# Raw buffers between the tokens, a fifth buffer for high halves, and outputs of the linear attention in pairs of heads

## The chip, the cores and the metric

One Trainium2 chip, 8 cores. Every core computes one block of 128 of the 1024 tokens, and no core talks to another. The metric is the device time in microseconds of the slowest core.

## What is computed

One layer of an encoder on x (1024 tokens x 1024 channels), all in float32: a norm modulated by c, one input projection, three token mixers on its parts, a gated merge, an output projection, and a gated feed-forward part. The reference, cut to what matters:

```python
mod = silu(c) @ w_ada + b_ada                      # shift1, scale1, gate1, shift2, scale2, gate2
h = rmsnorm(x, norm1_w) * (1 + scale1) + shift1
p = h @ w_in       # na_q,k,v; gla_q,k,v,g,lr; hg_q,f,i,g; gates
o_na = neighborhood_attention(na_q, na_k, na_v, na_rpb)      # 8 heads of 64, window 8 x 16, bias
o_gla = gla_branch(...)                            # 4 heads, key 64, value 128, both directions
o_hg = hgrn2_branch(...)                           # 4 heads, key 128, value 128, both directions
merged = g_na * (o_na @ w_proj_na) + g_gla * (o_gla @ w_proj_gla) + g_hg * (o_hg @ w_proj_hgrn)
x = x + gate1 * (merged @ w_out)
h = rmsnorm(x, norm2_w) * (1 + scale2) + shift2
x = x + gate2 * ((silu(h @ w_ffn_gate) * (h @ w_ffn_up)) @ w_ffn_down)
return rmsnorm(x, final_norm_w)
```

## The kernel before

The work is a fixed list of 79 pieces (PIECES, L55). A piece is what one block of weights (128 x 2048 floats, 1 MB, a few are smaller) is used for; it has one to eight units, each of which fills a PSUM bank. All engines walk the list in order. Numbers used later: 10 is P_GV1, 11 to 13 the own queries of the linear attentions, 14 and 15 the attention's keys (P_NK), 16 and 17 its values (P_NV; 17 is LAST_HS, the last to read the normed tokens of other blocks), 18 and 19 its queries (P_NQ), 20 to 23 P_G, 24 to 35 P_GATE, 36 to 41 P_PR (branch projections), 42 to 45 P_OUT, 46 to 67 P_UP, 68 to 78 P_DN.

A product is made exact enough by splitting both sides: HI is the weight rounded to fp32r (high_part on ScalarE, L931, timed at L942), LO the rest of it, written over the raw block (low_part on VectorE, L538, timed at L544), and TensorE adds HI x high, LO x high and HI x low of the tokens (split_product, 24 matmuls of 256 columns a unit; L601). A few pieces (RAW_ONLY) are used unsplit, the four P_OUT and the first P_UP among them.

Loads. SyncE issues all loads from one queue in the order of STREAM (L104), which holds the 79 pieces and 24 blocks of w_ada ("ada"). A planner (L117 to L148) hands each load the slot that comes free first: 4 slots of RING, and from certain pieces on further ones in memory that is no longer used (JOINS, L116: two each of spread, keys, na, bias, gates). A slot's load waits until the piece that had it before is done (BEFORE); the first load of a further slot waits for what frees it (L480 to L489). A spread slot lies in strips of 256 columns between the tokens that the core still needs (HS, two times 8 rows of 1024 tokens; the core's own block is block 3). Eight blocks of bias (BIAS, 320 KB each) are loaded with pieces 21 to 24, two with each; a small store of the gates' rows precedes piece 26 and waits for GT, and two loads of these rows precede piece 29.

Order on ScalarE and VectorE. SPLIT_AT[n] is the piece after or in which HI of piece n is made, LOW_AT[n] (L171) that of LO. In the pieces of CRITICAL (L201: 18 to 29, 32, 34, 36 to 45), the loop at a piece's head takes only what lies at most high_ahead or low_ahead (L204, L213) pieces ahead; the loop at its end takes all that is due.

Attention. NA_AT is 20. In steps 20 to 27 head k = p - 20 goes: TensorE makes the scores in PG (L775); VectorE's attend (L1501) adds the bias and takes the maximum (L1509); ScalarE's attend (L1124) takes the exponential (L1129); VectorE's normalise (L1514) scales the row (L1518, L1519); one step later TensorE transposes it (L718), and after every second head multiplies with the values (L785). On VectorE a step is attend(k), then the LO that are due, then normalise(k). On ScalarE, step 20 is the evacuation, NQ, attend(0) with HI of piece 22 in it, GT, then HI that are due. At step 26 and at the end of step 29 VectorE also has head_gates (L1494), the second of which waits for ScalarE's sigmoids. Step 32 transposes O (OTH, OTL).

Outputs of the linear attentions (outputs, L752): 8 heads, each with A x VO and two products with the states of both directions. HEADS gives heads 0 to 3 all 128 rows, heads 4 to 7 rows 0 to 63 or 64 to 127 in turn; head_cols gives heads 4, 5, 6, 7 columns 256, 768, 384 and 896 of PM, which is two PSUM banks of 512. The scores of a level (L748) run the same eight heads with one product each.

After the projections (merge, L1531, whose results mt0 and mt1 are transposed for P_OUT): residual (L1543) of the four output pieces, where VectorE first makes LO of pieces 47 and 48; then the second norm, with RDIAG (L1638) as the factor of TensorE's transposes (L918).

## Time and profile before

| what | us |
| --- | --- |
| median of 2 runs | 564.42 (563.71 to 565.12) |
| the profiled execution, its own time | 563.54 |
| its span on the slowest core, core 1 | 561.8 (all cores: 559.9 to 561.8) |

The profile is of one execution on the slowest core. Times in it are microseconds from the start of the span. PE is TensorE's matmul, PEld its weight load, DVE VectorE, ACT ScalarE, SP SyncE. A row of the timeline has start, duration, engine, line, operation, what it writes and reads, its form, how many were merged, and in brackets the idle time of the engine ahead of it with what ended it. A matmul's duration reaches beyond the start of the next; the distance between starts is what one costs.

### The profile page before, as it was taken

The page shows a single profiled execution, that of the slowest core. Times are in us where ns is not written, and L with a number is a line of the kernel's source. Part 1 is how long each engine was busy: PE and PEld are TensorE (multiplying, and loading weights), DVE is VectorE, ACT ScalarE, POOL GpSimd, SP SyncE. Part 2 cuts the span into 40 slices and gives each one's busy share as a digit, 9 for nine tenths or more (in the row PEclk, how much of TensorE's full clock was granted, in tenths as well). Part 3 has the DMA queues.
Part 4 walks back from the last instruction along what each step waited for, and adds up shares of the span by engine and source line. Part 5 has one row for each costly group of instructions (what it writes and reads, how often), then busy time and mean ns, then how long its engine had stood idle before and what let it go on. Part 6 is the DMA issues. An engine that isn't in the chain of part 4 may idle for free.

```text
span 561.8 us, 9273 instructions; the slowest of 8 cores (559.9 to 561.8 us)
## 1 busy us (share of the span) xinstructions
PE 539.2 (96%) x3700; PEld 472.1 (84%) x3700; DVE 407.0 (72%) x633; ACT 318.1 (57%) x412; POOL 15.2 (3%) x18
## 2 busy tenths in 40 slices
PE   4998999999999999999999999999999999999994
PEld 1286899888876898899999999787997889999883
DVE  3286765898776665688577854877689568999883
ACT  5533453433325553765645336876995368888851
POOL 0000000000000000001122100000000000000000
PEclk9999999999999999999999999999999999999998
DMA  8987795611330424505312129999899999999950
GB/s 238 335 277 248 218 298 197 218 66 58 112 130 23 152 112 155 207 14 170 141 76 76 62 88 269 328 320 322 301 317 312 343 307 339 337 342 316 335 197 37
DMA packets 21938, 117.88 MB, mean 210 GB/s; under 512 B 2168, under 2 KB 6664, under 8 KB 9096
## 3 DMA queue, kind: packets, MB, share of 16 engines
q1 hardware_dynamic: 21896, 117.30, 62.8%
q8 instruction: 29, 0.48, 0.3%
q14 instruction: 13, 0.11, 0.1%
HBM read 116.76 MB, written 0.53 MB: 209 GB/s over the span
## 4 chain that ended last, share of the span: by engine, by line
PE 81%; DVE 6%; ACT 6%; DMA 5%; issue 2%; SPq 0%; ACTq 0%; DVEq 0%
PE BANK L601 58%; PE PG L704 5%; DMA XT<-in_xt 3%; PE PG L731 2%; PE PM L718 2%; ACT HI L942 2%; DMA RAW<-in_stream 2%; PE PG L748 2%; PE PG L775 2%; PE BANK L660 1%; DVE XT L1323 1%; PE BANK L678 1%; DVE LO L544 1%; PE PG L797 1%; PE BANK L833 1%
## 5 line engine op out<-in xcount | busy, mean ns | idle before, releaser
L544 DVE TENSOR_TENSOR LO<-RAW,HI 128x2048 fp32r<-128x2048 f32 x72 | 162.0, 2258 | 19.3 <-ACT HI L942 18.1
L601 PE MATMUL BANK<-HI,HS 128*128 128x256 f32 x880 | 162.1, 286 | 1.6 <-DVE LO L544 1.2
L942 ACT ACTIVATE HI<-RAW 128x2048 fp32r<-128x2048 f32 x72 | 136.1, 1894 | 24.6 <-DMA RAW<-in_stream 18.2
L601 PEld LDWEIGHTS BANK<-HI,HS 128*128 128x128 f32 x880 | 137.0, 192 | 4.8 <-issue 2.4
L601 PE MATMUL BANK<-LO,HS 128*128 128x256 f32 x440 | 124.4, 283 | 0.0
L601 PE MATMUL BANK<-HS,HI 128*128 128x512 f32 (+1 forms) x384 | 110.8, 366 | 0.0
L601 PEld LDWEIGHTS BANK<-LO,HS 128*128 128x128 f32 x440 | 84.3, 192 | 0.0
L601 PEld LDWEIGHTS BANK<-HS,HI 128*128 128x128 f32 x384 | 69.7, 188 | 10.3 <-issue 0.2
L601 PE MATMUL BANK<-HS,LO 128*128 128x512 f32 (+1 forms) x192 | 69.6, 362 | 0.0
L1292 DVE CUSTOM_DVE_ANT_0 RAW<-RAW,CB 128x1024 f32<-128x1024 f32 x36 | 44.1, 1225 | 27.8 <-DMA RAW<-in_stream 26.8
L601 PE MATMUL BANK<-HI,H2H 128*128 128x256 f32 x168 | 49.0, 291 | 0.0
L601 PE MATMUL BANK<-LO,H2H 128*128 128x256 f32 x168 | 47.2, 281 | 0.0
L601 PE MATMUL BANK<-HI,H2L 128*128 128x256 f32 x168 | 47.2, 281 | 0.0
L601 PEld LDWEIGHTS BANK<-HS,LO 128*128 128x128 f32 x192 | 36.1, 188 | 4.7
L601 PEld LDWEIGHTS BANK<-HI,H2L 128*128 128x128 f32 x168 | 31.9, 190 | 0.0
L601 PEld LDWEIGHTS BANK<-HI,H2H 128*128 128x128 f32 x168 | 31.9, 190 | 0.0
L601 PEld LDWEIGHTS BANK<-LO,H2H 128*128 128x128 f32 x168 | 31.5, 188 | 0.0
L564 POOL TENSOR_TENSOR XB<-PXO 128x384 f32<-128x384 f32 x14 | 15.0, 1092 | 299.1 <-DVE QD L1463 263.5
L1033 ACT ACTIVATE FB<-BANK 128x512 f32<-128x512 f32 x8 | 4.8, 600 | 30.4 <-PE BANK L601 15.3
L1365 DVE TENSOR_TENSOR_SCAN PX<-FB,CK 128x128 f32<-128x128 f32 x42 | 17.9, 425 | 5.2 <-ACT FB L1103 3.8
L1014 ACT ACTIVATE V<-BANK 128x256 f32<-128x256 f32 x16 | 6.2, 386 | 24.4 <-PE BANK L601 19.8
L704 PE MATMUL PG<-HI,UH 128*128 128x512 f32 x44 | 17.6, 400 | 0.0
(273 smaller groups left out, 787.9 us busy)
## 6 DMA issues: line engine op xcount, KB each, us to landing
RAW<-in_stream SPq DMA_DIRECT2D x100, 1024.0 KB, 10.9
XT<-in_xt SPq DMA_DIRECT2D x4, 1024.0 KB, 13.3
BIAS<-in_bias SPq DMA_DIRECT2D x8, 320.0 KB, 9.6
RAW<-in_stream SPq DMA_DIRECT2D x2, 512.0 KB, 5.5
G<-gate_rows SPq DMA_DIRECT2D x2, 512.0 KB, 11.7
CSTG<-in_cst SPq DMA_DIRECT2D x1, 640.0 KB, 6.3
CB<-in_c SPq DMA_DIRECT2D x1, 512.0 KB, 4.1
XO<-in_xo SPq DMA_DIRECT2D x1, 512.0 KB, 11.7
```

Source lines behind the costliest of these rows:

```text
L544: ins = engine.tensor_tensor(part(LO, k, *c), part(RAW, k, *c), high_cols(p, *c).bitcast(F32), ALU.subtract)
L564: tell(engine.tensor_tensor(level_half(l, d, half), v[:, :, :, c], r[:, :, :, c], ALU.subtract), diff_ready[d])
L601: last = pe.matmul(to, l, r, start=(k == 0 and m == 0), stop=(k == n - 1 and m == 2))
L704: last = pe.matmul(PG[:, h * HALF:(h + 1) * HALF], l[:, t, :], wt(k, h * HALF, HALF)[r], start=(t == 0 and m == 0), stop=(t == KF - 1 and ...
L718: last = pe.transpose(PM[:, n * P:(n + 1) * P], src, IDENT)
L731: last = pe.matmul(PG[rows, d * P:(d + 1) * P], KDT[:, n, rows], (VA if d == 0 else V)[:, n, cols], start=(m == 0), stop=(m == len(ns) - 1))
L748: return pe.matmul(PG[:, head_cols(h)], XB[2 * l % 4][rows, tile, :], XB[2 * l % 4 + 1][rows, tile, :], start=True, stop=True)
L775: last = pe.matmul(PG[:, lo:hi], NQ[rows, k // 2, :], NK[rows, k // 2, lo:hi], start=True, stop=True)
L942: F(high_cols(p, 0, width), part(RAW, k, 0, width), ACT.Copy).then_inc(hi_done, 1)
L1014: ins = F(V[:, OTHER.index(pos), cols], to[:, 0:256], ACT.Copy)
L1292: step(dve.tensor_tensor_reduce(w, w, CB[:, :], 1.0, 0.0, ALU.mult, ALU.add, MOD[:, to:to + 1]))
L1365: step(dve.tensor_tensor_scan(PX[:, n, 1:], FB[:, pos * P:(pos + 1) * P], ONES, 1.0, ALU.mult, ALU.mult))
```

## The change

There is one more place in the list of slots, and three of them are spread. The two first spread slots move to the two last token blocks of HS and open after P_GV1; a third, in the block ahead of them, opens after LAST_HS. Loads of w_ada avoid spread slots where others are free. The second of the keys slots takes no raw block any more: it is a fifth buffer for high halves, from the end of the outputs on, and each HI takes the buffer that comes free first (HI_OF, HI_BEFORE). For pieces after 22 the split is planned 4 pieces ahead, before 3. BIAS, GATES and GG lie in rows of HS; three biases are loaded with the last w_ada block, the others with pieces 24 to 27. In the outputs, heads 4 and 5, and 6 and 7, run together: both products with A, then the first direction of both, then the second. The kernel's attention over heads is not edited otherwise. Where only names of operands change (head_gates and the sigmoids of GG and GATES) the hunks are left out.

```diff
@@ -18,8 +18,8 @@
 RING = 4
-RAWS = RING + 10
-SPREAD = (RING, RING + 1)
+RAWS = RING + 11
+SPREAD = (RING, RING + 1, RING + 2)
 NBANK = 3
@@ -113,22 +113,36 @@
-JOINS = [("spread", LAST_HS, P_GATE[-1]), ("keys", P_NV[1], NP), ("na", P_G[0] + 9, P_PR[-1]), ("bias", P_GATE[-1], NP),
-         ("gates", P_PR[-1], NP)]
-ROOM_OF = {RING + 2 * n + j: name for n, (name, _, _) in enumerate(JOINS) for j in range(2)}
-UNTIL = {RING + 2 * n + j: until for n, (_, _, until) in enumerate(JOINS) for j in range(2)}
-SLOT, BEFORE, NTH_LOAD = {}, {}, {}
+JOINS = [("spread", P_GV1, P_GATE[-1], 2), ("third", P_NV[1] - 0.1, P_GATE[-1], 1), ("keys", P_NV[1], NP, 2),
+         ("na", P_G[0] + 9, P_PR[-1], 2), ("bias", P_GATE[-1], NP, 2), ("gates", P_PR[-1], NP, 2)]
+ROOMS = [(name, at, until) for name, at, until, n in JOINS for _ in range(n)]
+ROOM_OF = {RING + k: name for k, (name, _, _) in enumerate(ROOMS)}
+UNTIL = {RING + k: until for k, (_, _, until) in enumerate(ROOMS)}
+UNTIL[RING + 4] = -1
+HI_OF, HI_BEFORE = {}, {}
+_high_free = [(-1, k) for k in range(RING)] + [(P_NV[1] + 1, RING)]
+_users = {}
+for _p in HIGHS:
+    _high_free.sort()
+    _, _k = _high_free.pop(0)
+    HI_OF[_p], HI_BEFORE[_p] = _k, _users.get(_k)
+    _users[_k] = _p
+    _high_free.append((_p + 1, _k))
+SLOT, BEFORE, NTH_LOAD, OPEN_FROM = {}, {}, {}, {}
 _last, _loads = {}, [0] * RAWS
...
 _free, _from = [(-1, k) for k in range(RING)], 0
-_free += [(JOINS[(k - RING) // 2][1] + 1, k) for k in range(RING, RAWS)]
+_free += [(ROOMS[k - RING][1] + 1, k) for k in range(RING, RAWS)]
 for _e in STREAM:
     _free = [f for f in _free if _e[0] != "w" or _e[1] <= UNTIL.get(f[1], NP)]
-    _free.sort(key=lambda f: f[0])
+    _free.sort(key=lambda f: (f[1] in SPREAD and _e[0] != "w", f[0]))
     _at, _k = _free.pop(0)
+    OPEN_FROM[_e] = _at
     if _e[0] == "w":
@@ -137,10 +151,10 @@
-        _ahead = {7: 2, 12: 2, 13: 3, 14: 3, 19: 2, 20: 3}.get(_e[1], 1) if _e[1] <= P_G[0] else 3
+        _ahead = {7: 2, 12: 2, 13: 3, 14: 3, 19: 2, 20: 3}.get(_e[1], 1) if _e[1] <= P_G[0] else 3 if _e[1] <= P_G[2] else 4
         if _e[1] in P_UP[1:4]:
             _ahead = _e[1] - (P_PR[-1] if _e[1] == P_UP[1] else P_OUT[0])
-        SPLIT_AT.append(0 if _e[1] in RAW_ONLY else max(_e[1] - _ahead, _from))
+        SPLIT_AT.append(0 if _e[1] in RAW_ONLY else max(_e[1] - _ahead, _from, (HI_BEFORE[_e[1]] or 0) + 1 if _e[1] > P_G[2] else 0))
         _free.append((_e[1] + 1, _k))
@@ -165,6 +179,14 @@
+BIAS_AT = {}
+for _h, _at in enumerate([P_GV1 + 2] * 3 + [LAST_HS + 1] * 5):
+    _e = next(e for e in STREAM if OPEN_FROM[e] >= _at)
+    if _h > 4:
+        _e = STREAM[STREAM.index(_e) + _h - 4]
+    BIAS_AT.setdefault(_e, []).append(_h)
@@ -316,13 +338,13 @@
         chunk = lambda j: hs_at + j * T * 4 + (OWN + 1) * P * 4
-        raw_place = [raw_at + k * COLS * 4 for k in range(RING)] + [chunk(0), chunk(7) + NAT * 4]
+        raw_place = [raw_at + k * COLS * 4 for k in range(RING)] + [chunk(0) + 2 * P * 4, chunk(8) + 2 * P * 4, chunk(8)]
         for first in (pxo_at, wk + 22528, hs_at + 48 * 1024, hs_at):
...
         LO = [at(f"LO{k}", o, raw_shape(k), F32R) for k, o in enumerate(raw_place)]
-        HI = [at(f"HI{k}", hi_at + k * COLS * 4, [P, COLS], F32R) for k in range(RING)]
+        HI = [at(f"HI{k}", hi_at + k * COLS * 4 if k < RING else raw_place[RING + 4], [P, COLS], F32R) for k in range(RING + 1)]
@@ -334,7 +356,7 @@
-            ap = HI[HIGHS.index(p) % RING][:, lo:hi]
+            ap = HI[HI_OF[p]][:, lo:hi]
             return ap.rearrange("p (k c) -> p k c", c=256) if slot_of(p) in SPREAD and hi - lo > 256 else ap
@@ -421,9 +443,13 @@
-        PAIRS = [at(f"PAIR{j}", chunk(15) if j == 7 else chunk(j) + 1024, [P, 2, 256]) for j in range(8)]
-        GATES, GG = PAIRS[0:6], PAIRS[6:8]
-        BIAS = [at(f"BIAS{h}", chunk(8 + h) if h < 7 else ss_at, [P, NAT]) for h in range(8)]
+        by_block = lambda ap: ap.rearrange("p (a b) -> p a b", b=P)
+        GONE = at("GONE", hs_at, [P, 16, T])
+        two_rows = lambda r, q: GONE[:, r:r + 2, q * P:q * P + 256]
+        GATES = [two_rows(2 * (j % 3), 4 if j < 3 else 1) for j in range(6)]
+        GG = [two_rows(6, 4), two_rows(11, 1)]
+        BIAS = [GONE[:, r:r + 5, q * P:(q + 1) * P] for r, q in ((0, 0), (5, 0), (10, 0), (0, 1), (6, 1), (0, 2), (6, 2))]
+        BIAS.append(by_block(at("BIAS7", ss_at, [P, NAT])[:, :]))
         NW = at("NW", q_at + 4096, [P, 2, P])
@@ -474,6 +500,8 @@
                     if name == "spread":
+                        sp.wait_ge(unit_done, UNITS_TO[P_GV1])
+                    if name == "third":
                         sp.wait_ge(unit_done, UNITS_TO[LAST_HS])
@@ -492,20 +520,17 @@
                     sp.dma_start(LUP[:, :, :, :], lup).then_inc(lup_ld, 16)
-                if e == ("w", P_G[1]):
-                    sp.wait_ge(unit_done, UNITS_TO[LAST_HS])
                 if e == ("w", P_NV[0]):
...
                                  ).then_inc(nw_ld, 16)
-                if e[0] == "w" and P_G[1] <= e[1] < P_G[1] + 4:
-                    j = e[1] - P_G[1]
-                    if j == 3:
-                        sp.wait_ge(pm_done, PM_AT["oa"] + 1)
-                    for h in (2 * j, 2 * j + 1):
-                        sp.dma_start(BIAS[h][:, :], bias[h]).then_inc(x_bias_ld[j], 16)
+                if e in BIAS_AT:
+                    for h in BIAS_AT[e]:
+                        sp.wait_ge(unit_done, UNITS_TO[P_GV1 if h < 3 else LAST_HS])
+                        if h == 7:
+                            sp.wait_ge(pm_done, PM_AT["oa"] + 1)
+                        sp.dma_start(BIAS[h], by_block(bias[h])).then_inc(x_bias_ld[h // 2], 16)
                 if e == ("w", P_GATE[2]):
@@ -755,11 +780,13 @@
                 pe.wait_ge(v_ready, 32)
-                for h, (tile, rows) in enumerate(HEADS):
-                    to = PM[:, head_cols(h)]
-                    pe.matmul(to, A[:, PLACE[h], :], VO[:, h // 4, (h % 4) * P:(h % 4 + 1) * P], start=True, stop=False)
-                    pe.matmul(to, QD[0][rows, tile, :], SS[rows, tile, 0, :], start=False, stop=False)
-                    last = pe.matmul(to, QD[1][rows, tile, :], SS[rows, tile, 1, :], start=False, stop=True)
+                for group in ((0,), (1,), (2,), (3,), (4, 5), (6, 7)):
+                    heads = [(PM[:, head_cols(h)], h) + HEADS[h] for h in group]
+                    for to, h, tile, rows in heads:
+                        pe.matmul(to, A[:, PLACE[h], :], VO[:, h // 4, (h % 4) * P:(h % 4 + 1) * P], start=True, stop=False)
+                    for d in range(2):
+                        for to, h, tile, rows in heads:
+                            last = pe.matmul(to, QD[d][rows, tile, :], SS[rows, tile, d, :], start=False, stop=(d == 1))
                 last.then_inc(pm_done, 1)
@@ -932,11 +959,13 @@
                     return
-                k, n = slot_of(p), HIGHS.index(p)
+                k = slot_of(p)
                 width = width_of(p)
                 act.wait_ge(raw_ld[k], 16 * NTH_LOAD[("w", p)])
-                if n >= RING:
-                    act.wait_ge(unit_done, UNITS_TO[HIGHS[n - RING]])
+                if HI_BEFORE[p] is not None:
+                    act.wait_ge(unit_done, UNITS_TO[HI_BEFORE[p]])
+                elif HI_OF[p] == RING:
+                    act.wait_ge(pm_done, PM_AT["oa"] + 1)
                 if p == 3:
...
...
@@ -1506,7 +1535,7 @@
                     m = k % 2
-                    step(dve.tensor_tensor_reduce(NS[m][:, :], PG[:, 0:NAT], BIAS[k][:, :], 1.0, -3.0e38, ALU.add, ALU.max,
+                    step(dve.tensor_tensor_reduce(by_block(NS[m][:, :]), by_block(PG[:, 0:NAT]), BIAS[k], 1.0, -3.0e38, ALU.add, ALU.max,
                                                   SM[:, 16 + m:17 + m]))
@@ -1535,7 +1564,8 @@
                 mg = MG[:, 4 * half:4 * half + 4, :].rearrange("p a b -> p (a b)")
-                step(tt(mg if b == 0 else TM[:, :], bank(p, 0)[:, :], GATES[2 * b + half].rearrange("p a b -> p (a b)"), ALU.mult))
+                by_gate = lambda ap: ap.rearrange("p (a b) -> p a b", b=256)
+                step(tt(by_gate(mg if b == 0 else TM[:, :]), by_gate(bank(p, 0)[:, :]), GATES[2 * b + half], ALU.mult))
                 dve.sem_inc(bank_free[ring_no(p, 0) % NBANK], 1)
                     own(dve, tt(mg, mg, TM[:, :], ALU.add), dve_step if b == 1 else mg_ready)
```

## Rows read from the trace of the kernel before

**Rows 1.** The page: busy time by engine, and DMA digits.
```profile
PE 539.2 (96%) x3700; PEld 472.1 (84%) x3700; DVE 407.0 (72%) x633; ACT 318.1 (57%) x412; POOL 15.2 (3%) x18
...
DMA  8987795611330424505312129999899999999950
```

**Rows 2.** Stretches: start:end, us, busy (count) of PE, PEld, DVE, ACT, POOL; clock, DMA share, GB/s.
```profile
252.00:336.00 84.00, 84.00 (x693) 81.75 (x693) 60.59 (x86) 42.55 (x63) 15.01 (x14) 1.00 0.28 98
461.00:523.00 62.00, 62.00 (x527) 61.95 (x527) 57.76 (x62) 52.17 (x64) 0.00 (x0) 1.00 1.00 328
```

**Rows 3.** The waits, TensorE, 336 to 460 us.
```profile
PE BANK L601 <- DVE LO L544: 1.4, 3, 0.9
PE PM L918 <- DVE RDIAG L1638: 1.0, 1, 1.0
PE PM L718 <- DVE NS L1519: 0.8, 1, 0.8
PE PG L775 <- issue: 0.8, 1, 0.8
```

**Rows 4.** The timeline of TensorE, 336 to 343 us.
```profile
336.54 0.39 PE L760 MATMUL PM<-VO,A 128*128 128x128 f32 x2
...
338.55 0.39 PE L760 MATMUL PM<-VO,A 128*128 128x128 f32 x2
...
339.50 0.49 PE L760 MATMUL PM<-VO,A 128*128 128x128 f32 x2
...
342.67 0.51 PE L601 MATMUL BANK<-HI,HS 128*128 128x256 f32 x2
```

**Rows 5.** The timeline of TensorE, 310 to 313 us.
```profile
310.53 1.70 PE L748 MATMUL PG<-XB,XB 128*128 128x128 f32 x16
312.16 0.51 PE L601 MATMUL BANK<-HI,HS 128*128 128x256 f32 x2
```

**Rows 6.** DMAs issued from 336.9 to 339.6 us: KB each, us to landing.
```profile
RAW<-in_stream SPq DMA_DIRECT2D x2, 1024.0 KB, 10.8
```

**Rows 7.** The timeline, 357 to 359 us.
```profile
357.54 0.16 DVE L1518 RECIPROCAL SM<-SM 128x1 f32<-128x1 f32 x1
357.62 1.92 ACT L942 ACTIVATE HI<-RAW 128x2048 fp32r<-128x2048 f32 x1 [0.17 <-ACT GT L1211]
357.73 0.55 DVE L1519 TENSOR_SCALAR NS<-NS,SM 128x640 f32<-128x640 f32 x1
...
358.52 0.77 PE L718 MATMUL PM<-CK,NS 128*128 128x128 f32 x5
```

**Rows 8.** The timeline, 391 to 440 us.
```profile
391.32 0.77 PE L718 MATMUL PM<-CK,NS 128*128 128x128 f32 x5 [0.82 <-DVE NS L1519]
...
407.93 0.50 PE L601 MATMUL BANK<-HI,HS 128*128 128x256 f32 x2 [0.94 <-DVE LO L544]
...
417.93 0.50 PE L601 MATMUL BANK<-HI,HS 128*128 128x256 f32 x2 [0.24 <-DVE LO L544]
...
435.84 0.50 PE L601 MATMUL BANK<-HI,OTH 128*128 128x512 f32 x1 [0.26 <-DVE LO L544]
...
439.83 0.69 DVE L1541 TENSOR_TENSOR MG<-MG,TM 128x512 f32<-128x512 f32 x1
```

**Rows 9.** The chain that ended last, 384 to 470 us: start, us, what.
```profile
435.17 10.90 DMA RAW<-in_stream
446.09 1.92 ACT HI L942
...
450.24 0.43 DVE X L1550
```

**Rows 10.** DMAs issued from 298.5 to 299 us.
```profile
RAW<-in_stream SPq DMA_DIRECT2D x1, 1024.0 KB, 5.9
```

**Rows 11.** The timeline, 544 us to the last product.
```profile
544.94 2.29 DVE L544 TENSOR_TENSOR LO<-RAW,HI 128x2048 fp32r<-128x2048 f32 x1 [0.19 <-ACT HI L942]
...
553.67 0.40 PE L704 MATMUL PG<-LO,UH 128*128 128x512 f32 x1
```

More of the change, by code:

```diff
@@ L1216, in _ @@
                     for j in range(2):
-                        own(act, F(GG[j][:, :, :], GG[j][:, :, :], ACT.Sigmoid), sigg_ready)
+                        own(act, F(GG[j], GG[j], ACT.Sigmoid), sigg_ready)
                     for j in range(GATES_RAW // 2):
-                        own(act, F(GATES[j][:, :, :], GATES[j][:, :, :], ACT.Sigmoid), sigm_ready)
+                        own(act, F(GATES[j], GATES[j], ACT.Sigmoid), sigm_ready)
                 if p == P_PR[0]:
@@ L1497, in head_gates @@
                     o = O[:, 4 * j:4 * j + 4, :].rearrange("p (a c) b -> p a (c b)", c=2)
-                    ins = tt(o, o, GG[j][:, :, :], ALU.mult)
+                    ins = tt(o, o, GG[j], ALU.mult)
                     own(dve, ins, dve_step if j == 0 else semaphore)
```

## The prediction, made before any run of the changed kernel

> **What bounds the kernel now.** I read the page first. TensorE is busy for 539.2 of 561.8 us, 96%; the row of DMA digits, 40 slices of 14.0 us, is low from the ninth slice and at eights and nines only from the 25th, about 337 us, to the 38th [rows 1]. The stretches say the same: from 252 to 336 us TensorE is busy for 84.00 of 84.00 us with the DMA engines at 0.28, and from 461 to 523 us it is busy for 62.00 of 62.00 with them at 1.00 [rows 2]. The granted clock is 1.00 in both, the level of 2.4 GHz. Next come the waits of TensorE from 336 to 460 us: six, 4.0 us in total, 1.4 for low halves from VectorE, 1.0 for RDIAG, 0.8 for a scaled softmax and 0.8 with no releaser [rows 3]. That bounds what earlier loads can give: even if all went, 4.0 us and a few tenths of refill behind each, under 1% of the time. On the other side, each weight piece is late only if its HI (ScalarE), its LO (VectorE) or something queued behind these is late, so the order of HI and LO on the two engines is what the change can spoil.
>
> **Outputs in pairs.** Before, heads 4 to 7 each run one full-height product and two of 64 rows. Three full heads take 336.54 to 338.55, 0.67 us each; the four with halves take 338.55 to 342.67, 4.12 us, and from the second on 1.06 each [rows 4]. How two 64-row products behave side by side is seen in a level's scores: 16 instructions, 8 of them full and 8 of 64 rows alternating between the halves, take 310.53 to 312.16, 1.63 us [rows 5]. Full ones start 0.11 us apart (six instructions make 0.67 in rows 4), so eight take 0.89 less the last step of 0.11, and 0.85 us is left from the last full one to the next full one, for 8 halves and both switches. A pair in the new order has 4 full instructions (0.34 to the last start), 8 halves (0.85) and 0.1 more behind the switch back (a first head with halves, coming from full ones, takes 0.95, the later ones 1.06): 1.28 us; two pairs 2.56. The gain is 1.6 us, on TensorE, which is full here. If the halves didn't overlap, only two of four there-and-back switches go, some 0.4 us each: 0.8 us. I take 1.6.
> The Trainium skill, "TensorEngine Tiling (Array Packing)", Restrictions and Gotchas, says that different row tiles cannot access the same PSUM bank simultaneously. By it a pair in one bank would be serial and the gain 0.8; by the addresses heads 4 and 5 (columns 256 and 768 of PM) lie in different banks, as in the level's scores, and the trace agrees there.
>
> **Loads between 252 and 352 us.** Pieces 15 and 16 go to the spread slots at the end of P_GV1, three biases go with ada23, and 21 and 22 no longer wait for the end of the keys. Nothing there was waited for [rows 2], so this moves about 3 MB (2 raw MB, 0.98 MB bias) ahead, nearly 10 us of transfer, into DMA engines at 28%, and gives nothing by itself. Bias in 512-byte runs is unseen as such. Two spread loads in 1 KB runs land 10.8 us after their issue [rows 6], a plain one in a full queue 10.90 [rows 9]. So the cost lies between 0 and, at twice the transfer time of 320 KB (1 us each at the 328 GB/s of rows 2), 8 us of DMA time, most of it before it is needed. I take 0. Strided operands of GATES, GG and BIAS keep their element counts; I take 0, at most 0.1 an operation as a bound for those on the way (8 NS): 0.8 us.
>
> **The split one piece further ahead.** This is the costly part. SPLIT_AT is n-3 for P_G[2] = 22 and n-4 from 23 on. So both 22 and 23 now have 19, and LOW_AT is 20 for both (before: 20 and 21). At step 20 VectorE runs attend(0), then all LO due, then normalise(0). ScalarE can't run HI of 23 earlier than before: the limit of one ahead stops it at the head of step 20, attend(0) holds HI 22, and HI 23 stands behind the exp and GT. There it runs from 357.62 to 359.54 [rows 7]. New is that VectorE, in order, waits for it ahead of normalise(0): LO 23 359.55 to 361.84, reciprocal and scaling end 0.7 later (as 357.54 to 358.28), about 362.55. TensorE's transposes of head 0 stood at 358.52 without a wait [rows 7] and now wait 4.0 us. Behind VectorE's wait stand normalise(0) and attend(1), on which ScalarE's exp(1) waits; none is late a second time: after a release at 362.6, scores 2 end at 367.5, while VectorE is done with NS (1.0), LO 24 (2.3) and normalise(1) (0.7) at some 366.8. Bounds: 3.6 (if some of the wait laps over) and 4.3. I take 4.0.
>
> **Steps 26 to 41.** The 0.82 us wait at 391.32 stays: NS, head_gates, one LO, then normalise stand on VectorE with one LO in both plans. The wait of 0.94 at 407.93 [rows 8] (LO 32 behind head_gates, which waits for ScalarE's sigmoids) goes, since LO 32 now comes at step 29 ahead of the gates: 1.1 us with its refill. Late next is LO 35 (0.24 at 417.93, stays), then VectorE itself: until piece 41, which starts 0.26 us late at 435.84 [rows 8], it has from OTH on 7 LO of 2.29, two OTL (1.9) and three merges of up to two operations of 0.69, 21.4 of 21.6 us. It starts about 1 us sooner now, but LO 41 comes ahead of the merge that releases the transposes mt0, so that it ends only 0.2 sooner. I take a gain of 0.2 by piece 41.
>
> **One raw buffer fewer.** Slot RING+4 holds high halves. Following the plan: 36 moves from the slot of 28 to one that needs attention's end; 39 waits for 32 (before 31), 45 for 38, 47 for 40 (before 39), 48 and 49 for the last projection (48 before: 40, issued 435.17). From 50 on each piece waits for the one nine back, before ten. What the end of the output stage waits for is piece 48: load 435.17 + 10.90, HI 446.09 + 1.92, LO of 2.29, and only then residual at 450.24 [rows 9], with four residuals and RDIAG behind, for which TensorE waits 1.0 [rows 3]. Now 48 is issued at the end of the last merge (439.83 + 0.69 [rows 8]), 440.5. A lone load lands in 5.9 us [rows 10], which would be 446.4. 41 is issued when 34 is done, just before 417.93, less the 1.1 us gained at 407: lands 422.7; then 42 to 48 and XO, 7.5 x 1.049 MB at 328 GB/s [rows 2], 3.2 us each: 446.7. Against 446.07 on the same clock that is 0.5 us later (0.3 to 0.6), and the 0.2 above is lost. Bounds: 0.2 sooner (no loss) and 1.5 later. I take 0.5 later in all.
> In the tail the DMA engines stay full, so no byte is late by the count: the last piece's LO ends at 547.23, its product starts at about 551 (3 us before the end at 554.07), 3.8 us of room [rows 11]. A piece up to then costs TensorE 2.94 us (527 instructions, 25 a piece, in 62.00 us [rows 2]), so nine buffers give 8 x 2.94 = 23.5 us from issue to use, less 4.2 for HI and LO, 19.3, where the load shown in rows 9 takes 10.9. Cost 0; if that cover were gone, see the last rival.
>
> **Sum.** -1.6 + 4.0 + 0.5 = +2.9 us. The profiled execution took 563.5 us around a span of 561.8; it would be 566.4. The median of the two runs is 564.4, 0.9 above that execution, so 567.3 us, 0.5% slower. No change by the 2% (11.3 us) that a measurement of this kernel can tell.
>
> **Rivals.** (a) The wait at step 20 does not form, because HI 23 is done before attend(0) asks for it, or the plan's step is read wrongly by me: -1.6 + 0.5 = -1.1, 563.3 us. Against it: HI in rows 7 stand in order on ScalarE; for it, ScalarE is far from full before 352 us, so an order that used it would do. Chance 0.15. (b) The look-ahead and the fuller buffers take all six waits as well: -1.6 - 4.0 - about 1 of refill = -6.6, 557.8 us. Against it: two of the waits (351 and 391 us) are chains through TensorE, ScalarE and VectorE that no load touches. 0.04. (c) The pairs don't overlap, so that the change doesn't do what its name says: +0.8 on the forecast, 568.1. Against it, rows 5. 0.08. (d) Slower by over 2%: the tail with nine buffers is bound by DMA. With 48 landing at 446.6 and 30 pieces and NF (half a piece) behind, the last lands at 446.6 + 30.5r, where r is the time of a piece; before, it landed some 2 us before its LO's start at 544.94 [rows 11], 543.0, r = 3.18. With 3.8 us of room it decides from a landing at 546.8, r = 3.28, and 11.3 us in all (8.4 beside the 2.9) need a landing at 555.2, r = 3.56, which is 295 GB/s for 109 us: 575.7 us. For it: a piece takes 3.2 us of DMA and 2.94 of TensorE, so each one eats 0.25 of the lead. Against it: the 328 GB/s of rows 2 in the very stretch. 0.04.
>
> **How the numbers follow.** The forecast has 0.69: its own range is 565.5 to 569. The whole range takes in (a) and (c): 562.3 to 570.3 us. Faster by over 2% is not reached by any case (all waits and the pairs give 1.2%): 0.01. Slower by over 2% is (d): 0.04. Within: 0.95.
>
> **What the profile would show.** Right: the eight heads' outputs in about 5.2 us (6.8 before); one wait of TensorE for a scaled softmax of some 4 us near 357 to 361, with two LO ahead of the first scaling; no wait near 407; the one near 391 still 0.8; piece 48 issued at the last merge; the up and down stages at 2.94 and 2.80 us a piece as before. It is wrong if the first scaling follows one LO, if the outputs take 6 us or more, or if TensorE waits for LO after 470 us.

## The result, and the profile of the changed kernel

The changed kernel takes 1.0112 times the time of the kernel before, 95% interval 1.0092 to 1.0132: 571.1 us (median of four runs, 570.82 to 571.47) beside 565.05 (median of ten). By the 2% it is no change; but the forecast of 567.3 us was 3.8 us short, and 571.1 lies outside the range. The direction was right and the size was not. Ratios compare the runs in which no die stood back behind the other; for two groups of experiments the chip lowered TensorE's clock for long stretches in every kernel, the one before too, and what is compared there ran in the same group.

I read core 1 in both profiles (spans 561.8 and 564.7 us; in the changed kernel's profile six cores have the full clock in the tail, and the longest of these is core 0 with 569.0). Its waits, TensorE, 336 to 462 us (columns as in [rows 3], us in total, times, longest):
```profile
PE PM L743 <- DVE NS L1548: 4.8, 2, 4.0
PE PM L945 <- DVE RDIAG L1668: 1.4, 1, 1.4
PE BANK L649 <- ACT MT L1177: 1.3, 1, 1.3
PE PG L802 <- issue: 0.8, 1, 0.8
PE PM L743 <- DVE MG L1571: 0.6, 1, 0.6
PE BANK L626 <- DVE LO L569: 0.2, 1, 0.2
```
Against [rows 3]: a softmax wait of 4.0 us is new, the wait for LO at 407 us has gone (1.4 in total became 0.2), and three waits toward the output stage have grown or are new. The timeline at step 20, VectorE and then TensorE:
```profile
352.59 2.29 DVE L569 TENSOR_TENSOR LO<-RAW,HI 128x2048 fp32r<-128x2048 f32 x1
356.81 2.29 DVE L569 TENSOR_TENSOR LO<-RAW,HI 128x2048 fp32r<-128x2048 f32 x1 [1.93 <-ACT HI L971]
359.02 0.15 DVE L1547 RECIPROCAL SM<-SM 128x1 f32<-128x1 f32 x1
359.21 0.55 DVE L1548 TENSOR_SCALAR NS<-NS,SM 128x640 f32<-128x640 f32 x1
```
```profile
359.82 0.93 PE L743 MATMUL PM<-CK,NS 128*128 128x128 f32 x5 [3.98 <-DVE NS L1548]
360.40 0.78 PE L626 MATMUL BANK<-HI,HS 128*128 128x256 f32 x2
360.97 0.41 PE L626 MATMUL BANK<-LO,HS 128*128 128x256 f32 x1
```
Two LO stand ahead of the reciprocal, as forecast, and TensorE waits 3.98 us. What was not forecast is in the lines behind it: two HI products take 0.78 in the place of 0.51 ([rows 4] has that form). The stretches of the same core (columns as in [rows 2]; the clock is the third from the right) say why, and the last two show the load queue:
```profile
355.00:360.00 5.00, 1.02 (x6) 0.56 (x5) 3.16 (x4) 3.85 (x3) 0.00 (x0) 1.00 0.74 259
360.00:363.40 3.40, 3.40 (x19) 3.40 (x19) 3.18 (x6) 2.36 (x4) 0.00 (x0) 0.54 1.01 349
...
395.00:400.00 5.00, 5.00 (x53) 4.83 (x52) 4.10 (x5) 4.08 (x6) 0.00 (x0) 1.00 0.24 97
400.00:405.00 5.00, 5.00 (x52) 4.70 (x52) 3.51 (x2) 4.70 (x5) 0.00 (x0) 1.00 0.07 13
```
The granted clock behind the wait is 0.54 for 3.4 us, the 1.2 GHz level but for its edge. It is low there on all eight cores, for 3.4 us on six of them and for 6.8 on cores 2 and 3; before, it is 1.00 on all. And from 395 to 405 us the DMA engines do nearly nothing. In the kernel before three of these stretches read:
```profile
360.00:363.40 3.40, 3.40 (x23) 2.66 (x22) 2.71 (x3) 2.50 (x4) 0.00 (x0) 1.00 0.99 345
...
395.00:400.00 5.00, 5.00 (x45) 4.87 (x45) 4.17 (x3) 4.66 (x5) 0.00 (x0) 1.00 0.96 328
400.00:405.00 5.00, 5.00 (x53) 4.83 (x50) 1.46 (x3) 4.79 (x7) 0.00 (x0) 1.00 0.73 274
```
What becomes of piece 48, ScalarE and then VectorE and TensorE, to be held against [rows 9]:
```profile
446.95 1.91 ACT L971 ACTIVATE HI<-RAW 128x2048 fp32r<-128x2048 f32 x1 [8.38 <-DMA RAW<-in_stream]
448.77 0.58 ACT L1177 ACTIVATE MT<-PM 128x512 f32<-128x512 f32 x1
449.84 1.91 ACT L971 ACTIVATE HI<-RAW 128x2048 fp32r<-128x2048 f32 x1 [0.50 <-DMA RAW<-in_stream]
```
```profile
451.79 2.29 DVE L569 TENSOR_TENSOR LO<-RAW,HI 128x2048 fp32r<-128x2048 f32 x1 [0.53 <-ACT HI L971]
454.00 0.42 DVE L1580 TENSOR_TENSOR X<-BANK,G 128x256 f32<-128x256 f32 x1
...
459.23 0.29 DVE L1668 TENSOR_SCALAR RDIAG<-CK,SM 128x128 f32<-128x128 f32 x1
```
```profile
459.66 2.02 PE L945 MATMUL PM<-RDIAG,X 128*128 128x128 f32 x16 [1.36 <-DVE RDIAG L1668]
```
In the kernel before, ScalarE's rows were these:
```profile
442.93 1.91 ACT L942 ACTIVATE HI<-RAW 128x2048 fp32r<-128x2048 f32 x1 [6.72 <-DMA RAW<-in_stream]
444.75 0.58 ACT L1148 ACTIVATE MT<-PM 128x512 f32<-128x512 f32 x1
446.09 1.91 ACT L942 ACTIVATE HI<-RAW 128x2048 fp32r<-128x2048 f32 x1 [0.76 <-DMA RAW<-in_stream]
```
The order is the same in both: HI 47 waits for its load (8.38 us, before 6.72) with the turn mt1 behind it. HI 48 starts at 449.84, 3.75 after the 446.09 of [rows 9], and the products behind RDIAG start 3.76 after those of the kernel before (455.90). So on this core the landing of 48 sets where the last part begins. The chain that ended last shows when its load was issued:
```profile
441.67 0.70 DVE MG L1571
442.44 7.38 DMA RAW<-in_stream
449.84 1.92 ACT HI L971
```
It goes out at the end of the last merge, as forecast, and takes 7.38 us, where the forecast had 6.2 (440.5 to 446.7). Of the 3.75 us, 2.30 are the kernel's own lateness up to here (the turn mt0 starts at 437.28, before at 434.98), and 1.45 are the load's.

Starts on TensorE's timeline cut the span into stretches, us, one core of each kernel but for two rows of means (the names are those of the experiments below):

| | outputs to scores 1 | scores 1 to 2 | to turn mt0 | to RDIAG's products | to the end |
|---|---|---|---|---|---|
| before, core 1 | 21.37 | 4.83 | 72.91 | 20.92 | 105.9 |
| before, mean of eight cores | 21.36 | 4.83 | 72.93 | 21.17 | 105.2 |
| changed, core 1 | 19.71 | 10.39 | 72.40 | 22.38 | 105.0 |
| changed, core 0 | 19.70 | 10.19 | 72.40 | 24.88 | 105.8 |
| changed, mean of the six at full clock | 19.70 | 10.30 | 72.39 | 23.56 | 105.5 |
| nine idle products, core 1 | 19.71 | 8.89 | 72.40 | 25.45 | 105.8 |
| both orders mended, core 1 | 19.71 | 4.83 | 72.57 | 24.16 | 107.5 |
| before, one raw fewer, core 1 | 21.37 | 4.83 | 73.62 | 22.41 | 105.0 |
| before, pairs and LO 32, core 6 | 19.71 | 4.84 | 74.98 | 20.86 | 105.3 |
| keys buffer back, core 1 | 19.71 | 4.83 | 72.87 | 20.87 | 105.0 |
| mended, residual first, core 2 | 19.71 | 4.83 | 72.58 | 20.39 | 109.6 |
| keys buffer back, residual first, core 2 | 19.71 | 4.84 | 72.88 | 20.85 | 105.7 |

The first column is the pairs: 1.66 us. The second is step 20: +5.56, of which 3.98 is the wait and 1.5 the clock. The means of the changed kernel add up to 6.0 us more than those of the kernel before, close to the 6.3 of the ratio: -1.66, +5.46, -0.53, +2.39 and +0.31. Core 1 is the mildest of the six in the fourth column (+1.46), core 0 the hardest (+3.75). The start of the outputs itself differs by up to 2 us between the single-core rows (334.8 to 336.8), so a single span says less than these differences.

### The profile page after: what moved, and what is told of

Its sections match the earlier page's. It is cut to its first block, busy times and chain, and to the rows that moved or that the text cites. A ratio compares the mean times of both kernels' runs of the same rounds, so it can differ in the third digit from the quotient of the medians.

```text
span 581.5 us, 9273 instructions; the slowest of 8 cores (564.7 to 581.5 us)
## 1 busy us (share of the span) xinstructions
PE 553.3 (95%) x3700; PEld 486.7 (84%) x3700; DVE 406.9 (70%) x633; ACT 317.9 (55%) x412; POOL 15.2 (3%) x18
## 4 chain that ended last, share of the span: by engine, by line
PE 82%; ACT 6%; DVE 5%; DMA 5%; issue 1%; SPq 0%; ACTq 0%; DVEq 0%
PE BANK L626 58%; PE PG L729 6%; DMA XT<-in_xt 3%; PE PM L743 2%; PE PG L756 2%; ACT HI L971 2%; DMA RAW<-in_stream 2%; PE PG L773 2%; PE BANK L685 1%; DVE LO L569 1%; DVE XT L1352 1%; PE PG L802 1%; PE BANK L649 1%; PE BANK L703 1%; PE BANK L715 1%
## 5 line engine op out<-in xcount | busy, mean ns | idle before, releaser
L626 PEld LDWEIGHTS BANK<-HI,HS 128*128 128x128 f32 x880 | 138.5, 194 | 3.6 <-issue 2.4
L626 PE MATMUL BANK<-HI,H2H 128*128 128x256 f32 x168 | 53.3, 317 | 0.0
L626 PE MATMUL BANK<-LO,H2H 128*128 128x256 f32 x168 | 51.2, 305 | 0.0
L626 PE MATMUL BANK<-HI,H2L 128*128 128x256 f32 x168 | 51.2, 305 | 0.0
L626 PEld LDWEIGHTS BANK<-HI,H2L 128*128 128x128 f32 x168 | 37.1, 221 | 0.0
L626 PEld LDWEIGHTS BANK<-HI,H2H 128*128 128x128 f32 x168 | 37.1, 221 | 0.0
L626 PEld LDWEIGHTS BANK<-LO,H2H 128*128 128x128 f32 x168 | 37.1, 221 | 0.0
L729 PE MATMUL PG<-HI,UH 128*128 128x512 f32 x44 | 19.4, 440 | 0.0
```

Of the source, the lines that this page charges most:

```text
L626: last = pe.matmul(to, l, r, start=(k == 0 and m == 0), stop=(k == n - 1 and m == 2))
L729: last = pe.matmul(PG[:, h * HALF:(h + 1) * HALF], l[:, t, :], wt(k, h * HALF, HALF)[r], start=(t == 0 and m == 0), stop=(t == KF - 1 and ...
```

## The experiments

The theories at the outset: O, the time is lost to the order on VectorE and ScalarE (LO 23 ahead of normalise(0), HI 47 ahead of mt1); L, to later loads; C, the clock falls for another reason than the wait. W (a late piece 48 costs time only because the residual stands behind its casts) and D (the loads set the pace whatever the order) came with the last runs.

**The order at step 20, by itself.** The kernel before with `LOW_AT[P_G[3]] = P_G[0]`: LO 23 at step 20.

> The kernel before with only LOW_AT of piece 23 moved from 21 to 20. Theory O: this one move makes the wait: 4.1 us more for the first scaled softmax, then 3.4 us at half clock, so 5.6 us more in all, ratio 1.010, almost all that the whole change costs. Theory L: nothing, since the loads are as before: under 0.5 us. Theory C (clock falls for another reason): 4.1 us more and no half clock near 360, ratio 1.007.

599.46 us (9 runs, 597.99 to 600.62) beside 593.51 (7 runs, 592.54 to 595.57) on a chip that lowered the clock: 1.010, without an interval, as no run of that group had the full clock throughout. The traces bear it out: TensorE waits 4.5 us for NS on core 5, behind the wait every core has 3.4 or 6.8 us at half clock, and on cores 4 to 7, whose clock is full ahead of it, scores 1 to 2 take 10.85 to 11.66 us in the place of 4.83. Theory O holds at step 20: one cast earlier in the list is worth about 1%, with no buffer moved. The opposite edit on the changed kernel, `LOW_AT[n] = n - 2` for the eight pieces from 23 on, took the wait away there (590.85 us beside 593.51), and was made again on a chip where only the tail's clock was lowered:

> The changed kernel with the order at token step 20 mended alone (the LO casts from 23 on one piece later); HI 47 still stands ahead of the mt1 turn. No wait of 4 us and no half clock at step 20. If the tail is set by the landing of piece 48 and what stands behind it (theory W or L), HI 47's order does not matter: TensorE waits 3 to 4 us for mt1 and less for RDIAG, and the ratio is that of the run with both mended, 1.004 (1.002 to 1.006). If HI 47's order costs by itself, 1.007 or more.

1.0008 (0.9993 to 1.0022), under the 1.002 to 1.006 expected. On core 1 the transposes of head 0 come without a wait, and TensorE waits 2.0 us for mt1 and 1.4 for RDIAG. Between 1.0112 and 1.0008 the tail's clock differs too, so this ratio is no clean price for the order.

**Is it the wait that lowers the clock?** Extra products into a tile that nobody reads, ahead of the wait for head 0. First 27 of them were to last 3 us; each took 0.44 us, four times what I had reckoned, 11.92 us in all, and the run only showed 1.0222 (1.0165 to 1.0279) with the clock full behind them. With 9:
```diff
+                    if k == 1:
+                        for _ in range(9):
+                            pe.matmul(PV[:, 0:256], ONES, CK[:, 0:256], start=True, stop=True)
                     pe.wait_ge(p_scaled, k)
```


> The changed kernel with 9 extra products at token step 20 (the run with 27 showed that each takes 0.44 us of TensorE, so these last some 4.0 us: as long as the wait for the scaled probabilities of head 0 that they stand ahead of). Nothing else moves. Theory C (the fall to 1.2 GHz behind the wait comes from TensorE's standing idle in it): the transposes of head 0 come at the same 360 to 361 us, the granted clock is full behind them on all cores, and piece 22 is done 1.5 to 1.7 us earlier than in the changed kernel. Rival (the clock falls there for the work behind it): half clock at the same place, piece 22 no earlier. For the whole time theory L says that only what the loads follow comes out of it: 1.008 to 1.011 where the changed kernel has 1.011.

The timeline of core 1:
```profile
357.82 4.15 PE L807 MATMUL PV<-CK 128*128 128x256 f32 x18
361.88 0.77 PE L743 MATMUL PM<-CK,NS 128*128 128x128 f32 x5
```
The transposes come as late as before and take 0.77 in the place of 0.93. The stretch behind them has the full clock, where the changed kernel had 0.54:
```profile
361.80:365.20 3.40, 3.40 (x29) 3.32 (x29) 3.22 (x6) 2.09 (x4) 0.00 (x0) 1.00 0.94 227
```
Scores 1 to 2 fell from 10.39 to 8.89, and no core has half clock there. So TensorE's standing idle lowers the clock, and that costs 1.50 us on top of the 3.98. The Trainium skill, "TensorE: Matmul & The Clock Gate", HAM oscillation, says that a long enough wait leaves the array at the lower clock when work comes back; this case agrees, at 1.2 GHz behind a wait of 4.0 us, and shows no fall behind the single waits of 0.8 us. The whole came to 1.0099 (1.0073 to 1.0126), which can't be told from the 1.0112 of the changed kernel: on core 1 the stretch before RDIAG grew to 25.45, so what was saved came back as a wait for the loads.

**HI 47 behind the turn mt1.** In high_ahead `return 5 if p == P_PR[-1] else NP`.

> The changed kernel, but the HI cast of piece 47 is put behind the mt1 turn in ScalarE's list instead of ahead of it (the pieces of the last group are cast 5 ahead). Theory O (step 20 and the order of HI 47 ahead of mt1): step 20 keeps its wait of 4 us and its half clock, TensorE's wait for mt1 at 450 us (1.6 to 2.5 us by core) goes or falls under 0.5 us, the second half clock that cores 0 and 6 have at 452.7 us is gone, and the ratio to before falls from 1.011 to 1.007 (1.006 to 1.009). Theory L (the loads of the last group are late whatever the order, because one raw buffer fewer holds them back): TensorE waits as long a little later, for HI 47 or LO 47, and the ratio stays at 1.010 to 1.012.

1.0144 (1.0104 to 1.0184): no gain, and more than either theory had. The wait for mt1 is gone, and that for RDIAG is 3.6, 4.8 and 5.7 us on cores 0, 1 and 5, with half clock behind it on seven of eight (in the changed kernel two have half clock near there). Theory O was wrong in this half, and L right in kind: the wait moves to the next thing that hangs on the loads.

**Both orders mended.** The changed kernel with `LOW_AT[n] = n - 2` for the eight pieces from 23 on, and HI 47 behind the turn mt1.

> The changed kernel with both orders mended: the LO casts of the eight pieces from 23 on are listed one piece later (two pieces ahead of their use, no longer ahead of the normalisation of head 0), and HI 47 stands behind the mt1 turn. Theory O: no wait at step 20 beyond the 0.8 us for the keys' cast at 391, no half clock, no wait for mt1. What is left are the outputs in pairs (-1.65), the wait at 407 gone (-1.1), the keys' transposes waiting for the merge (+0.3) and what the last group's loads cost: ratio to before 0.995 (0.993 to 0.998). Theory L (the buffer given away costs 1.6 us or more whatever the order): 0.998 to 1.001.

1.0040 (1.0024 to 1.0055), worse than either expectation. Its longest wait, core 1:
```profile
PE PM L947 <- DVE RDIAG L1670: 4.7, 1, 4.7
```
and what its ScalarE does while the output pieces run:
```profile
447.23 1.91 ACT L973 ACTIVATE HI<-RAW 128x2048 fp32r<-128x2048 f32 x1 [1.50 <-DMA RAW<-in_stream]
450.32 1.91 ACT L973 ACTIVATE HI<-RAW 128x2048 fp32r<-128x2048 f32 x1 [1.18 <-DMA RAW<-in_stream]
452.41 0.42 ACT L1266 ACTIVATE XN<-X 128x256 f32<-128x256 f32 x1 [0.17 <-DVE X L1585]
```
HI 48 still starts 1.1 us later than in [rows 9], though step 20 no longer costs anything: what is saved ahead of 440 us turns into a wait.

**The kernel before with pairs, and LO 32 a piece earlier** (`LOW_AT[32] = 29`).

> The kernel before with two edits: outputs in pairs, and the LO cast of piece 32 one piece earlier, so that the wait of TensorE at 407 us goes. Buffers as before. Theory O: -1.65 and -1.1 us, ratio 0.995 (0.993 to 0.997), no half clock anywhere in the token stages. If what pairs save comes back as a longer wait at step 20 or at 391 (VectorE sets the pace there): 0.997 to 0.999, with those waits 1 us longer.

1.0014 (0.9998 to 1.0030), above both expectations. The 1.66 us are there (19.71), and gone by the turn mt0 (74.98 for 72.91). On core 6:
```profile
PE PM L719 <- DVE NS L1522: 2.9, 2, 2.0
PE BANK L602 <- DVE LO L545: 1.7, 2, 1.4
```
The 2.0 us come from HI 23, which stood 2.43 us for its load until 358.66 (with the changed kernel's earlier loads, below, it stands for none on core 1); on the eight cores such waits come to 1.0 to 2.0 us between 353 and 375. The wait at 407 us came back as 1.4 at 417. Pairs alone (no LO 32) gave 592.52 beside 593.51 us on the chip with the lower clock. So in the kernel before the pairs' saving is lost again in these steps, where the casts wait for their loads.

**The buffer alone.** The kernel before with `UNTIL[RING + 3] = -1`: one keys buffer never takes a weight piece.

> The kernel before, with one of its two keys buffers never used for a weight piece: nothing else is changed, the casts stand where they stood, outputs are not in pairs. Theory L (a buffer fewer lets the load queue run dry at 395 to 401 us, between piece 35 and piece 36, and as the DMA engines are full from 405 us to the level of the tail the gap is never made good, so that piece 48 lands later by most of it): piece 48 lands 1.5 to 3 us later, TensorE's wait for mt1 or for RDIAG grows by the same, no wait at token step 20; ratio to before 1.003 to 1.006, with half clock behind a long wait up to 1.008. Theory O (what the change costs is the order on VectorE and ScalarE): 1.000 to 1.002.

1.0071 (1.0045 to 1.0096). The DMA share from 395 to 400 us is 0.55 (before 0.96), HI 48 starts at 448.06, 2.0 later than in [rows 9], and TensorE waits on core 1:
```profile
PE PM L919 <- DVE RDIAG L1639: 2.1, 1, 2.1
```
On core 5 it waits 3.0 us for mt1 and has half clock behind it, on core 7 half clock twice. One buffer costs 4 us without any change of order, on the slowest core. Not all of it is the gap at 395 us: on core 7, the slowest of the profile, HI waits 1.2 and 2.2 us for loads between 357 and 365, and the stretch to mt0 is 76.03 us (72.87 to 73.70 on the others). The changed kernel has its third token buffer for those loads and doesn't show this part, so its own price for the buffer is not 4 us but what the fourth column of the table grew by: 1.5 us on core 1, 2.4 on average, 3.75 on core 0, where I had put 0.5. With the buffer back that column is at 20.87 again.

**One megabyte into the gap.** Both orders mended, and piece 35 put into a token buffer (a spread slot), so that 36 finds a ring buffer open:
```diff
-    _free.sort(key=lambda f: (f[1] in SPREAD and _e[0] != "w", f[0]))
+    _free.sort(key=lambda f: (_e == ("w", P_GATE[-1]) and f[1] not in SPREAD, f[1] in SPREAD and _e[0] != "w", f[0]))
```


> The changed kernel with both orders mended (ratio 1.004), and one more edit: piece 35, the last gate piece, goes into the token buffer that piece 28 leaves (which no later piece may use) in the place of the ring buffer that piece 27 leaves, so that this one is open for piece 36. No instruction on TensorE, VectorE or ScalarE moves. Theory L: the gap in the load queue ahead of piece 36 shrinks from some 9 us to about 4, piece 48 lands 2 to 3 us earlier, TensorE's wait for RDIAG falls from 4 to 5.5 us to 1.5 to 3 and the half clock behind it goes on most cores; ratio 0.997 (0.994 to 1.000). Theory O: the ratio stays at 1.003 to 1.005.

1.0017 (1.0005 to 1.0029), from 1.0040: about a third of the 0.7% that theory L expected. The DMA share at 395 to 400 us is 0.39 on core 2 (0.07 on core 1 without the edit), for 35 now waits for piece 28 and lands later itself. Six of eight cores still have half clock behind RDIAG. TensorE's wait for RDIAG averages 3.6 us over the eight cores, 4.6 without the edit. No order on an engine was changed here, so a fuller load queue at 400 us does bring time at 456; of the ratios alone the two intervals just meet.

**The changed kernel without the fifth buffer of high halves** (no `UNTIL[RING + 4] = -1`, four high buffers, splits three ahead; a first run of it gave 592.54 beside 593.51 us on the chip with the lower clock).

> The changed kernel without its fifth buffer of high halves: the keys buffer serves raw pieces again and the casts of LO go back behind it; outputs in pairs, the third token buffer and the weights between the tokens stay. Theory L: the load queue stays full at 395 to 405 us, piece 48 lands no later than before, no wait at step 20 over 0.8 us, and what the pairs save is mostly lost to VectorE by 417 us, as in the kernel before with pairs: ratio 0.998 (0.996 to 1.000). If something else of the change costs time (the 512-byte rows of the token buffers, the place of the modulation tables), it shows here as over 1.002.

0.9960 (0.9942 to 0.9978): 0.4% under the kernel before and 1.5% under the changed one. All that the change loses, and more, hangs on that one buffer and the splits that it allows. The DMA share at 395 to 405 us is 0.97 and 1.01, scores 1 to 2 are 4.83, and no wait for NS but the 0.8 at 391. The pairs pay here, and HI 23 stands for no load; the earlier loads are the difference from the kernel before with pairs that bears on this, but no run separates the third token buffer from the two that open earlier.
The 0.4% is more than the profiled cores differ, because the kernel before was profiled in one of its short executions: its eight spans average 561.0 us there and 562.7 over the 18 runs compared here, where the ten runs without the fifth buffer average 560.4.

**Does a late piece 48 have to cost anything?** In the code nothing of the residual needs piece 48. VectorE runs LO 47 and 48 ahead of it, ScalarE HI 48 and 49 ahead of its squares. Moved behind RDIAG and its root, on the kernel with both orders mended:
```diff
 def low_ahead(p):
     if p in P_OUT:
-        return P_UP[2] - P_OUT[0] if p == P_OUT[0] else 0
+        return 0
...
                     own(dve, ts(RDIAG[:, :], IDENT, SM[:, 36:37], None, ALU.mult), xn_ready)
+                    low_part(dve, P_UP[1])
+                    low = P_UP[2]
                     second_norm()
```
(and on ScalarE HI 48 behind the root, 49 behind H).

> The changed kernel with both orders mended (1.004), and the casts of piece 48 (HI on ScalarE, LO on VectorE), of 49 (HI) and LO 47 moved from ahead of the residual and its norm to behind RDIAG and its root. The loads stay as they are. Theory W (a late load costs the tail only because the residual stands behind the casts of 48 and 49 on VectorE and ScalarE): RDIAG comes 2.6 us after the last out piece, as in the kernel before (453.17 to 455.75), so near 453.3 in the place of 456.9; TensorE waits 1 to 1.5 us for it in the place of 4 to 5.5; no half clock there; after that the loads of the tail have 4 us of slack at most: ratio 0.996 (0.994 to 0.999). Theory D (the loads pace this stretch whatever the order): TensorE waits as long a little later, for HI or LO of 47 to 50, and the ratio stays above 1.002.

0.9942 (0.9922 to 0.9962), on a chip that gave the tail 0.81 of the clock from 465 us on in six of the profiled cores. Theory W holds: TensorE's wait for RDIAG is 1.0 us on every core, with no half clock behind it, and mt0 to RDIAG's products fell from 24.16 to 20.39. Since a slow tail hides late loads, it was run again elsewhere:

> The same kernel as mended_residual_first, on another chip, where the clock of the tail is full if the chip grants it (in the run before, six cores of eight had 1.9 us in the place of full speed's 1.6 for every piece from 465 us on, which leaves the loads more time). On the two cores at full speed RDIAG was no longer late, piece 46 was done 2.2 us earlier than in the kernel before, but from piece 65 on every HI cast started as its load landed, and piece 78 was done 0.45 us earlier on one and 1.4 us later on the other. Theory: at full speed the loads pace the end of the tail, and the gain of 0.6% shrinks: ratio 0.999 (0.997 to 1.003). Rival (the loads do not matter there): 0.994 as in the run before.

1.0005 (0.9995 to 1.0014). The tail is 109.6 us on core 2, 3.9 longer than with the same move and the buffer back (105.7, next run). ScalarE waits there for loads again and again, 16.0 us in 18 waits behind 455 us (before 3.5 in four); three of them:
```profile
507.85 1.92 ACT L973 ACTIVATE HI<-RAW 128x2048 fp32r<-128x2048 f32 x1 [0.50 <-DMA RAW<-in_stream]
...
511.45 1.92 ACT L973 ACTIVATE HI<-RAW 128x2048 fp32r<-128x2048 f32 x1 [1.21 <-DMA RAW<-in_stream]
...
517.95 1.92 ACT L973 ACTIVATE HI<-RAW 128x2048 fp32r<-128x2048 f32 x1 [1.67 <-DMA RAW<-in_stream]
```
TensorE waits in the tail for low halves of U (the gated products), which stand behind LO casts on VectorE:
```profile
PE PM L745 <- DVE UL L1557: 2.4, 4, 1.2
```
The longest of the four is not due to a load:
```profile
469.61 0.30 PE L745 MATMUL PM<-CK,U 128*128 128x128 f32 x1 [1.22 <-DVE UL L1557]
```
There VectorE runs LO after LO since 459.5 and no HI waits for a load: it catches up on the casts that were moved. It costs 1.4 us (the second turn of U starts 15.29 us behind RDIAG's products, with the buffer back 13.91). The other three waits lie behind 514 us, among the late loads, and the last turn of U starts 76.14 us behind RDIAG's products for 72.64. So some 2 us of the longer tail follow the loads at full clock with nine buffers, and 1.4 the order.

**The same move where the buffer is back, and in the kernel before.**

> The same kernel as slot_back_residual_first, on another chip. It gives the raw buffer back, so its piece 78 should land some 1 us earlier than in the mended kernel with the fifth high buffer. Without the move of the casts it had 0.996 at full speed. Theory: RDIAG's wait is 1.2 us on all cores, and what the loads leave of it at the end of the tail is 0 to 1 us: ratio 0.995 (0.993 to 0.997). If the loads pace its tail too: 0.996 to 0.999.

0.9949 (0.9934 to 0.9963), 562.93 us beside 565.95: the best version, faster than both kernels, and on core 2 no wait of TensorE is listed behind 462 us. On the chip with the slower tail it had 0.9932 (0.9908 to 0.9957). The move alone on the kernel before, run there too:

> The kernel before with the same move of the casts of 47 to 49 behind RDIAG, nothing else. Its residual stood 0.2 to 0.9 us behind LO 48: theory W expects 0.2 to 0.7 us on the slowest core, ratio 0.999 (0.997 to 1.001). If the move itself costs something (LO 47 between RDIAG and the second norm's cast), it shows here as over 1.001.

0.9968 (0.9952 to 0.9985), a little more gain than the 0.999 expected; how much of it a full clock would leave was not tried.

## Why the prediction was wrong

- **Outputs in pairs, -1.6.** Right: -1.66. That their saving lasts hangs on the earlier loads: in the kernel before with pairs it is gone by the turn mt0.
- **Loads between 252 and 352 us, 0.** No price was seen: with the keys buffer back the kernel is faster. But "gives nothing by itself" missed that without them HI 23 comes late once the pairs have moved everything ahead of it forward.
- **The wait at step 20, "I take 4.0".** Its mechanism and size were right, 3.98, LO 23 behind HI 23. The step that failed is that the price was taken as the wait's length. With the half clock behind it the stretch grew by 5.56, and filling the wait with products took 1.50 of that away. The sum has no term for the clock: everything behind the wait was priced at the full clock of the kernel before.
- **Steps 26 to 41.** The wait at 407 went and those at 391 and 417 stayed. The turn mt0 waits 0.62 for MG. The stretch to mt0 gained 0.51, where 0.2 was forecast.
- **One raw buffer fewer, "I take 0.5 later in all".** This step failed too, and by more: +1.46 on core 1, at the edge of its bound of 1.5, +2.39 on average and +3.75 on core 0. The issue of 48 at the end of the last merge was right. What was mis-sized is the queue behind which it lands: counted from piece 41 it gave 6.2 us from issue to landing, and it took 7.38 on core 1. Not looked at was that between the issues of 35 and 36 nothing can be loaded, and that from 405 us on the DMA engines have next to no slack (0.96 to 1.00 of the time even before), so that the gap is hardly made good. Left out too was the price of a late landing for those behind it in line: mt1 behind HI 47, the residual and its squares behind the casts of 48 and 49, and half clock once more behind such a wait.
- **The tail, 0.** Right for the changed kernel within 0.3 us on average (105.5 for 105.2), and it starts late there. Where it starts 5 us sooner (orders mended, residual first) it is 3.9 us longer than with the buffer back, of which some 2 follow the loads: the mechanism of rival (d), at a size far under its 2%.
- **The sum.** +2.9 forecast, +6.3 measured by the ratio, +6.0 by the means of the table. Of the 3.1 us between forecast and means, 1.5 are the clock behind the wait (5.46 for 4.0), 1.9 the buffer (2.39 for 0.5) and 0.3 the tail; the other two terms take off 0.6 (0.53 gained to mt0, where the forecast let its 0.2 be lost, and 0.06 by the pairs). On core 1, which I read, the terms make +4.0 and the outputs started 1.09 sooner, so that its span grew by just the 2.9 forecast: luck, since two terms were too small there as well. Core 0 stands 4.3 us above it: it waits 2.5 us for mt1, and has half clock once more at 453 us, as core 6 has.

What stays open: how much of the buffer's price is the gap at 400 us and how much the later waits of 45 to 49 for their slots, as the run that filled part of the gap moved only a third of what was expected; and how much HI 47's order would count at full clock with step 20 mended.

## What to carry to other kernels

Price a wait of TensorE by what the profile shows behind it too: 4 us of idling cost 5.5. Read more than one core: the one read here had the mildest form of the loss. Before giving away a load buffer, look for the place where the queue would run dry, and ask whether the DMA engines have slack behind it; here, as far as the runs show, a gap at 400 us was paid at 456. And look at what stands in line behind a cast that waits for a load: moving it behind the critical chain took the late load's price away, until VectorE's backlog and then the loads themselves cost time in the tail.

## What the runs showed of the hardware

In the profiles of this case TensorE's granted clock fell to 0.5, for 3.4 or 6.8 us, behind every wait of 4.0 us or more seen at full clock. Behind waits of 1.0 to 3.9 us it fell on some cores and not on others: it fell behind 1.0 (core 3 with pairs and LO 32, the last of several waits in a row) and 2.5 us (core 0 of the changed kernel, mt1), and did not fall behind 3.6 (core 0 with HI 47 behind mt1, RDIAG). It never fell behind the 0.8 us at 391. With LO 23 early, on the chip of lower clock, it fell so behind waits of 3.6 to 4.5 us. An extra product of 256 float32 columns was run as two passes of 0.22 us. With the DMA share at 1.00 and more pieces queued, the engines moved 325 to 344 GB/s (core 2 with the residual first, 405 to 510 us), which is a piece of 1 MB every 3.0 to 3.2 us.
